# The lower parts of the first expert item's weight units, shared between VectorE and GpSimd

## The chip, the cores and the metric

The kernel runs on one core of one Trainium2 chip. The metric is the device time of one execution in microseconds; lower is better. Before the change the median of three runs was 1578.19 us (1576.83 to 1578.66).

## The reference, cut to what matters

A two-layer encoder trunk over 256 tokens of width 1024, in float32. Each layer has a token mixer and a channel mixer. The channel mixer of the second layer, in which the change lies, is a mixture of experts: eight SwiGLU experts with hidden width 3584, of which each token uses two.

```python
logits = hf @ w_router + b_router
top_v, top_i = lax.top_k(logits, 2)
top_w = jax.nn.softmax(top_v, axis=-1)
for e in range(8):
    out = out + combine[:, e:e + 1] * ((silu(hf @ w_gate[e]) * (hf @ w_up[e])) @ w_down[e])
```

## The kernel before, in words

**Weights as a stream.** All large weights are read from HBM as units of 128 x 2048 float32 (1 MB), in the order in which TensorE uses them. The sync engine (SP) issues one load for each unit (`load`, line 658 issues it) into one of 16 slots; a slot's next load waits until TensorE has used the unit before (`s_used`, a count of used units).

**Products in three parts.** Where accuracy is wanted, a unit is split: ScalarE copies it to a rounded upper part in a ring (line 1001, `s_hi` counts them), and VectorE subtracts that from the raw weights in place, which leaves the lower part (line 1472, `s_lo` counts them). TensorE then computes each product as three matmuls: upper by upper, upper by lower, lower by upper (`product`, lines 1695 to 1697). In the expert phase the upper parts lie in a ring of three buffers, so ScalarE's part of unit k waits until TensorE has used unit k - 3.

**The expert phase.** `SEQUENCE` lists its items: "H" is half of expert 0, with 21 units, "B" an expert with 128 tokens and 42 units, "S" one with 64 tokens and 42 units. H and B use split units and three matmuls, S uses the raw weights and one pass. The order is H, S, H, S, B, S, B, S, and then a loop of S items. The first item, H, does not depend on the router's choice of experts; while it runs, VectorE also works out which expert takes which place (`weights`, `positions`, `by_position`, `overflow`, `overflow_items`, lines 1622 to 1673). SP waits for that list (`s_tab`, set at line 1648) ahead of the first load of the second item.

**Order within an item.** An H item has four groups of hidden columns (512, 512, 512 and 256). A group has gate units, up units and down units; TensorE's order (`item`, from line 2059 on) is gate 0, up 0, gate 1, transposes of hidden 0, up 1, down 0, transposes of hidden 1, and so on. In units of the first item: gate 0 is units 0 and 1, up 0 is 2 and 3, gate 1 is 4 and 5, up 1 is 6 and 7, down 0 is 8 and 9, gate 2 is 10 and 11, up 2 is 12 and 13, down 1 is 14 and 15, gate 3 is 16, up 3 is 17, down 2 is 18 and 19, down 3 is 20. Ahead of each unit TensorE waits for `s_lo`. Between the units VectorE does, in an order written out by hand (`ahead`, lines 1505 to 1509, and the calls after it), the gating (`gate_silu`, line 1479), the hidden product (`hidden`, line 1491) and the lower part of the transposed hidden values (`hidden_lo`, line 1500); these three read one input from PSUM. The lists' functions stand between the splits of units 3 to 12.

**GpSimd.** Its queue holds loads of small parameters, two additions in each mixer (line 726, 128 x 512, both inputs in SBUF), and at its end one load of the last norm's parameters, which waits until the items ahead of the loop are done (lines 732 and 733).

Of the kernel before, what the change touches and what calls it, by code (L numbers as in the profile page):

```python
# [9 lines left out]
F32 = mybir.dt.float32  # L10
F32R = mybir.dt.float32r
I32 = mybir.dt.int32
ALU = mybir.AluOpType
# [24 lines left out]
MOE_BASE = 2 * MIX_UNITS + ITEM_UNITS  # L38
# [23 lines left out]
HALVES = 1 + N_EXP  # L62


OVER, TWICE = 5, 2 * N_EXP
POSITIONS = 8 + OVER

# [174 lines left out]
def build(nc, x, consts, ln_in, w_mix, b_forget, lam_qk, diff_g,  # L242
          ln_mix, ln_ffn, w_router, b_router, w_item, out):
    with ExitStack() as ctx:
# [103 lines left out]
        def w_lo(slot):  # L348
            if slot == SLOTS_A:
                return lo_w[:]  # L350
            return lo_a[:, slot, :] if slot < SLOTS_A else lo_b[:, SLOTS - 1 - slot, :]
# [101 lines left out]
        def sem(name):  # L453
            return ctx.enter_context(nc.semaphore(name))

        s_raw = [sem(f"raw_loaded_{s}") for s in range(SLOTS)]
        s_hi = sem("hi_split")
        s_lo = sem("lo_split")
        s_used = sem("unit_used")
        s_cst = sem("const_loaded")  # L460
        s_par = sem("params_loaded")
# [98 lines left out]
        class Item:  # L560
# [22 lines left out]
            def loads(self, k):  # L583
                n = SLOT_USES[self.at + k]
                return 16 * n if self.turn is None else self.turn * (16 * USES_PER_ITEM) + 16 * n

            def hi_slot(self, k):
                return HI_SLOT[self.at + k]
# [120 lines left out]
        @block.gpsimd  # L709
        def _(pool):  # L710
            pool.dma_start(lamq, lam_qk.rearrange("(o l) m d -> o l m d", o=1).to_broadcast([P, DEPTH, 4, HD])).then_inc(s_par, 16)
            for l in range(DEPTH):
                pool.dma_start(bfc[:, l:l + 1], b_forget[l:l + 1].rearrange("o f -> f o")).then_inc(s_par, 16)
            pool.dma_start(diffg2, diff_g.rearrange("(o l) f -> o l f", o=1).to_broadcast([P, DEPTH, P])).then_inc(s_par, 16)
            pool.dma_start(b_rt, b_router.to_broadcast([P, N_EXP])).then_inc(s_par, 16)
            pool.dma_start(w_rt[:], w_router[0].rearrange("(k p) e -> p k e", p=P)).then_inc(s_par, 16)
            for l in range(DEPTH):


                pool.wait_ge(s_tpl, l * 16 + 8)  # L720
                pool.dma_start(ln_gb[:], ln_mix[l:l + 1].to_broadcast([P, 2, D])).then_inc(s_gb, 16)


                pool.wait_ge(s_gm, l * 6 + 2)
                for t in range(TILES):
                    nc.gpsimd.tensor_tensor(cat[:, t, 0:512], gates[:, t, 0, 0:512], gates[:, t, 1, 0:512], ALU.add).then_inc(s_pch, 1)
                if l == 0:
                    pool.wait_ge(s_lnd, 2)
                    pool.dma_start(ln_gb[:], ln_ffn[l:l + 1].to_broadcast([P, 2, D])).then_inc(s_gb, 16)


            pool.wait_ge(s_used, LOOP_BASE)
            pool.dma_start(ln_gb_last[:], ln_ffn[DEPTH - 1:DEPTH].to_broadcast([P, 2, D])).then_inc(s_gbl, 16)
# [350 lines left out]
        def _(dve):  # L1084
# [379 lines left out]
            def item(it, before=None, split_from=0, lists=None):  # L1464

                def splits(first, last, of=it):
                    for k in range(first, last + 1):
                        if of is None or not of.big:
                            return
                        slot = slot_of(of.at + k)  # L1470
                        dve.wait_ge(s_hi, of.split(k) + 1)
                        nc.vector.tensor_tensor(w_lo(slot), raw(slot), w_hi[:, of.hi_slot(k), :].bitcast(F32),  # L1472
                                                ALU.subtract).then_inc(s_lo, 1)

                def gate_silu(g):
                    dve.wait_ge(s_sig, it.n * 4 + (g + 1))
                    if it.big:
                        n = it.of.width[g]
                        nc.vector.tensor_tensor(sig[:, 0:n], sums(0, n), sig[:, 0:n], ALU.mult).then_inc(s_gs, 1)
                    else:  # L1480
                        n = it.of.width[g] // 2
                        nc.vector.tensor_tensor(sig[:, 0:n], ps[:, 0, 0:n], sig[:, 0:n], ALU.mult).then_inc(s_gs, 1)  # L1482

                def hidden(g):

                    dve.wait_ge(s_used, it.unit(it.of.up[g] + it.of.units[g]))
                    dve.wait_ge(s_gs, it.n * 4 + (g + 1))
                    dve.wait_ge(s_tr, it.n * 4 + g)
                    if it.big:
                        n = it.of.width[g]  # L1490
                        nc.vector.tensor_tensor(hid[:, 0:n], sums(2, n), sig[:, 0:n], ALU.mult).then_inc(s_hd, 1)
                    else:
                        n = it.of.width[g] // 2
                        nc.vector.tensor_tensor(hid[:, 0:n], ps[:, 2, 0:n], sig[:, 0:n], ALU.mult).then_inc(s_hd, 1)

                def hidden_lo(g):
                    if it.big:
                        n = it.of.width[g] // P
                        dve.wait_ge(s_th, it.n * 4 + (g + 1))
                        nc.vector.tensor_tensor(hid_lo[:, 0:n, :].rearrange("p b n -> p (b n)"),  # L1500
                                                sums(6, n * P),
                                                hid_hi[:, 0:n, :].rearrange("p b n -> p (b n)").bitcast(F32), ALU.subtract).then_inc(s_tl, 1)


                ahead = ([5, 6, 8, 10, 11, 14, 15, 16, 18, 19, 22, 26, 30, 34, 36, 38, 41] if it.of is WHOLE else
                         [3, 4, 5, 6, 7, 8, 9, 10, 10, 11, 12, 14, 16, 18, 19, 20, 20])

                def splits_to(m):
                    splits(ahead[m - 1] + 1 if m else 3, ahead[m])

                splits(split_from, 2)
                if before is not None:
                    copy_down_lo(before)
                splits_to(0)
                if lists:
                    lists[0]()
                splits_to(1)
                gate_silu(0)
                if before is not None:
                    add_item(before.n, column(item_cw, before.col))  # L1520
                splits_to(2)
                if lists:
                    lists[1]()
                splits_to(3)
                hidden(0)
                splits_to(4)
                if lists:
                    lists[2]()
                splits_to(5)
                hidden_lo(0)  # L1530
                dve.wait_ge(s_sT, it.n + 1)
                gather_matrix(column(item_rk, it.next_col()), it.x_big())
                if not it.big:

                    dve.wait_ge(s_sTe, it.n + 1)
                    nc.vector.memset(ps[64:128, 4, :], 0.0)
                    nc.vector.memset(ps[0:64, 5, :], 0.0).then_inc(s_zr, 1)
                splits_to(6)
                gate_silu(1)
                splits_to(7)  # L1540
                if lists:
                    lists[3]()
                splits_to(8)
                hidden(1)
                splits_to(9)
                if lists:
                    lists[4]()
                splits_to(10)
                hidden_lo(1)
                splits_to(11)  # L1550
                gate_silu(2)
                splits_to(12)
                hidden(2)
                splits_to(13)
                hidden_lo(2)
                splits_to(14)
                gate_silu(3)
                splits_to(15)
                hidden(3)
                splits_to(16)  # L1560
                hidden_lo(3)
                if it.x_big():
                    tokens_lo(it.n + 1, it.next_banks())
                    splits(0, 2, it.next_split())
# [127 lines left out]
        def _(pe):  # L1692
# [363 lines left out]
            def item(it, before=None):  # L2056

                def project(g, first, bank, second_half=None):
                    units, width = it.of.units[g], it.of.width[g]
                    n, cols = KT // units, min(512, width)  # L2060
                    for u in range(units):
# [9 lines left out]
                        for j in range(n):  # L2071
                            kt = u * n + j
                            if it.big:
                                for b in range(width // cols):
                                    o = j * width + cols * b
                                    ins = product(ps[:, bank + b, 0:cols], x_hi[:, kt, :], x_lo[:, kt, :],
                                                  wh[:, o:o + cols], wl[:, o:o + cols], kt == 0, kt == KT - 1)
                            else:
# [12 lines left out]
                def down(g):  # L2091
# [5 lines left out]
                    for u in range(it.of.units[g]):  # L2097
# [7 lines left out]
                        for j in range(2):  # L2105
                            b = 2 * u + j
                            first, last = g + b == 0, g == 3 and b == blocks - 1
                            for half in range(2):
                                o = 1024 * j + 512 * half
                                if it.big:  # L2110
                                    ins = product(ps[:, 4 + half, :], hid_hi[:, b, :], hid_lo[:, b, :],
                                                  wh[:, o:o + 512], wl[:, o:o + 512], first, last)
                                else:
# [119 lines left out]
```

## Time and profile before

| what | us |
| --- | --- |
| median of 3 runs | 1578.19 |
| lowest and highest run | 1576.83, 1578.66 |
| span of the profiled execution, first to last instruction | 1571.3 |
| TensorE matmuls busy in it | 1488.4 |
| VectorE busy | 870.2 |
| ScalarE busy | 663.2 |
| GpSimd busy | 13.3 |

The page gives the profiled execution's span; a run's time has, beside the span, what lies ahead of the first and behind the last instruction. PE is TensorE, PEld its weight loads, DVE is VectorE, ACT is ScalarE, POOL is GpSimd, SP or SPq is the sync engine and its queue of loads. Busy shares are averages over stages with different limits, so a stage is read from the windows and the timeline of that stage.

### The profile page before, as it was taken

What the parts mean: (1) busy time and instruction counts of PE and PEld (TensorE: products, weight loads), DVE (VectorE), ACT (ScalarE), POOL (GpSimd) and SP (SyncE); (2) the same over time, 40 slices, a digit from 0 to 9 for tenths busy, and PEclk for the clock granted to TensorE, in tenths of its full rate; (3) what the DMA queues carried; (4) which work ended last, traced back from release to release, by engine and by line L of the source; (5) the groups of instructions that cost most, each with busy time, mean ns of one, the idle gap of its engine ahead of it and who ended that gap; (6) DMA issues with size and microseconds to landing.
All of it is one profiled execution on the core that took longest, in us unless ns stands there. A gap on an engine that the chain in (4) does not pass through costs nothing.

```text
span 1571.3 us, 18412 instructions
## 1 busy us (share of the span) xinstructions
PE 1488.4 (95%) x7512; PEld 1056.4 (67%) x7512; DVE 870.2 (55%) x872; ACT 663.2 (42%) x658; POOL 13.3 (1%) x18
## 2 busy tenths in 40 slices
PE   4999999999998999999999999989999999999885
PEld 3987887888887987887753684458863688734222
DVE  5548687555557548687930682069941499510103
ACT  3447664334334347664610560057720477400001
POOL 0000010000000000010000000000000000000000
PEclk9999999999999999998999999999999999999998
DMA  8353264455553353269899999999999999999994
GB/s 305 141 215 121 84 252 163 185 187 187 188 187 144 125 214 121 94 241 380 332 362 425 425 425 425 425 425 425 425 425 424 426 424 426 424 426 425 425 424 182
DMA packets 67011, 473.77 MB, mean 302 GB/s; under 512 B 8064, under 2 KB 8192, under 8 KB 10096
## 3 DMA queue, kind: packets, MB, share of 16 engines
q1 hardware_dynamic: 66096, 467.98, 73.8%
q0 software_dynamic: 832, 4.63, 0.8%
q8 instruction: 59, 0.97, 0.2%
q14 instruction: 24, 0.20, 0.0%
HBM read 471.53 MB, written 1.05 MB: 301 GB/s over the span
## 4 chain that ended last, share of the span: by engine, by line
PE 74%; DVE 11%; DMA 8%; ACT 4%; issue 2%; SPq 1%; DVEq 0%; ACTq 0%
PE ps L1695 17%; PE ps L1696 17%; PE ps L1697 17%; PE ps L2081 12%; DMA raw_b<-in_w_item 7%; PE ps L2115 5%; DVE lo_a L1097 2%; PE ps L2041 2%; DVE lo_b L1472 1%; ACT w_hi L750 1%; SPq L700 1%; PE ps L2088 1%; PE ps L1866 1%; ACT w_hi L1001 1%; DMA raw_a<-in_w_mix 1%
## 5 line engine op out<-in xcount | busy, mean ns | idle before, releaser
L1097 DVE TENSOR_TENSOR lo_a<-raw_a,w_hi 128x2048 fp32r<-128x2048 f32 (+1 forms) x113 | 249.3, 2214 | 146.6 <-ACT w_hi L750 145.7
L1695 PE MATMUL ps<-w_hi,act_hi 128*128 128x512 f32 (+1 forms) x640 | 250.2, 391 | 14.8 <-DVE act_lo L1166 12.0
L750 ACT ACTIVATE w_hi<-raw_a 128x2048 fp32r<-128x2048 f32 (+1 forms) x113 | 208.4, 1851 | 126.4 <-PE ps L1697 120.8
L1697 PE MATMUL ps<-w_hi,act_lo 128*128 128x512 f32 (+1 forms) x640 | 247.0, 386 | 0.0
L1696 PE MATMUL ps<-lo_a,act_hi 128*128 128x512 f32 (+1 forms) x640 | 246.4, 385 | 0.0
L1695 PEld LDWEIGHTS ps<-w_hi,act_hi 128*128 128x128 f32 x640 | 123.1, 192 | 40.6 <-DVE lo_a L1097 8.7
L1472 DVE TENSOR_TENSOR lo_a<-raw_a,w_hi 128x2048 fp32r<-128x2048 f32 x60 | 136.7, 2289 | 20.8 <-ACT w_hi L1001 20.3
L1695 PE MATMUL ps<-w_hi,x_hi 128*128 128x512 f32 (+1 forms) x352 | 136.4, 387 | 7.0 <-DVE lo_b L1472 5.9
L2081 PE MATMUL ps<-raw_b,x_small 128*64 128x512 f32 (+1 forms) x712 | 136.6, 533 | 6.3 <-DMA raw_b<-in_w_item 6.2
L1472 DVE TENSOR_TENSOR lo_b<-raw_b,w_hi 128x2048 fp32r<-128x2048 f32 x55 | 125.1, 2287 | 31.0 <-ACT w_hi L1001 30.7
L1697 PEld LDWEIGHTS ps<-w_hi,act_lo 128*128 128x128 f32 x640 | 122.6, 192 | 23.8
L1696 PEld LDWEIGHTS ps<-lo_a,act_hi 128*128 128x128 f32 x640 | 123.1, 192 | 22.2
L1697 PE MATMUL ps<-w_hi,x_lo 128*128 128x512 f32 (+1 forms) x352 | 134.3, 381 | 0.0
L1001 ACT ACTIVATE w_hi<-raw_a 128x2048 fp32r<-128x2048 f32 x60 | 114.8, 1917 | 43.9 <-PE ps L1697 42.4
L1001 ACT ACTIVATE w_hi<-raw_b 128x2048 fp32r<-128x2048 f32 x55 | 105.8, 1923 | 47.4 <-PE ps L1697 42.7
L1020 ACT ACTIVATE hidT<-ps 128x512 f32<-128x512 f32 (+1 forms) x20 | 10.9, 545 | 265.9 <-PE ps L2088 265.9
L2081 PEld LDWEIGHTS ps<-raw_b,x_small 128*64 128x64 f32 x712 | 49.3, 137 | 85.7 <-issue 65.5
L2081 PE MATMUL ps<-raw_a,x_small 128*64 128x512 f32 (+1 forms) x480 | 99.3, 560 | 4.0 <-DMA raw_a<-in_w_item 4.0
L1482 DVE TENSOR_TENSOR sig<-ps,sig 128x512 f32<-128x512 f32 (+1 forms) x20 | 12.4, 618 | 163.7 <-ACT sig L1012 163.7
L1695 PEld LDWEIGHTS ps<-w_hi,x_hi 128*128 128x128 f32 x352 | 66.6, 189 | 24.0 <-issue 8.5
L2081 PEld LDWEIGHTS ps<-raw_a,x_small 128*64 128x64 f32 x480 | 32.9, 137 | 63.8 <-issue 50.2
L1697 PEld LDWEIGHTS ps<-w_hi,x_lo 128*128 128x128 f32 x352 | 66.4, 189 | 13.2
(266 smaller groups left out, 2152.4 us busy)
## 6 DMA issues: line engine op xcount, KB each, us to landing
raw_a<-in_w_item SPq DMA_DIRECT2D x189, 1024.0 KB, 16.8
raw_b<-in_w_item SPq DMA_DIRECT2D x168, 1024.0 KB, 21.4
raw_a<-in_w_mix SPq DMA_DIRECT2D x60, 1024.0 KB, 4.9
raw_w<-in_w_item SPq DMA_DIRECT2D x21, 1024.0 KB, 21.3
raw_a<-in_w_mix SPq DMA_DIRECT2D x8, 512.0 KB, 3.5
ln_gb<-in_ln_mix POOLq DMA_DIRECT2D x2, 1024.0 KB, 4.7
cst<-in_consts SPq DMA_DIRECT2D x1, 1206.5 KB, 19.8
h<-in_x SPq DMA_DIRECT2D x2, 512.0 KB, 7.6
```

The lines of the kernel that those rows point to most:

```text
L700: sp.dma_start(raw(slot), w_item[bass.ds(e + 1, 1), k].rearrange("a p n -> p (a n)")).then_inc(s_raw[slot], 16)
L750: nc.scalar.activation(w_upper(g)[:, 0:n], raw(slot)[:, 0:n], ACT.Copy).then_inc(s_hi, 1)
L1001: nc.scalar.activation(w_hi[:, of.hi_slot(k), :], raw(slot), ACT.Copy).then_inc(s_hi, 1)
L1097: nc.vector.tensor_tensor(w_lo(slot)[:, 0:n], raw(slot)[:, 0:n], w_upper(g)[:, 0:n].bitcast(F32), ALU.subtract).then_inc(s_lo, 1)
L1472: nc.vector.tensor_tensor(w_lo(slot), raw(slot), w_hi[:, of.hi_slot(k), :].bitcast(F32), ALU.subtract).then_inc(s_lo, 1)
L1695: nc.tensor.matmul(dst, xh, wh, start=start, stop=False)
L1696: nc.tensor.matmul(dst, xh, wl, start=False, stop=False)
L1697: return nc.tensor.matmul(dst, xl, wh, start=False, stop=stop)
L1866: ins = nc.tensor.matmul(ps[:, heads_bank(g), hh * width:(hh + 1) * width], wT[:, turned_bank(g, r) - 6, hh, :], v_sb[:, r, v0:v0 + width] ...
L2041: ins = nc.tensor.matmul(ps[:, banks[b], j * width:(j + 1) * width], h[:, t, o:o + P], gath[:, t, 0:width], start=(t == 0), stop=(t == TIL ...
L2081: ins = nc.tensor.matmul(ps[64 * b:64 * b + 64, bank, 0:width // 2], x_small[:, kt, :], raw(slot)[:, o:o + width // 2], start=kt == 0, sto ...
L2115: ins = nc.tensor.matmul(ps[64 * half:64 * half + 64, 4 + half, :], hidT[:, b % (blocks // 2), a:a + 64], raw(slot)[:, o:o + 512], start=f ...
```

## The change

In the first item, for units 3 to 20, VectorE subtracts only the first 1536 columns, and GpSimd, in a loop of its own, waits for the unit's upper part and subtracts the last 512. A new semaphore, `s_lo_end`, counts GpSimd's parts. TensorE waits for `s_lo` at the start of a unit as before, and for `s_lo_end` ahead of the first matmul that reads column 1536 or later. All other items are as before.

```diff
+SHARED_UNITS = list(range(MOE_BASE + 3, ITEM_AT[1]))
+SHARED_AT = 1536
...
+        s_lo_end = sem("lo_split_end")
...
+            def lo_ahead(self, k):
+
+                return SHARED_AT if self.at + k in SHARED_UNITS else 2048
+
...
+            for g in SHARED_UNITS:
+                slot = slot_of(g)
+                pool.wait_ge(s_hi, SPLIT_INDEX[g] + 1)
+                nc.gpsimd.tensor_tensor(w_lo(slot)[:, SHARED_AT:2048], raw(slot)[:, SHARED_AT:2048],
+                                        w_hi[:, HI_SLOT[g], SHARED_AT:2048].bitcast(F32), ALU.subtract).then_inc(s_lo_end, 1)
 
             pool.wait_ge(s_used, LOOP_BASE)
...
                         dve.wait_ge(s_hi, of.split(k) + 1)
-                        nc.vector.tensor_tensor(w_lo(slot), raw(slot), w_hi[:, of.hi_slot(k), :].bitcast(F32),
-                                                ALU.subtract).then_inc(s_lo, 1)
+                        n = it.lo_ahead(k) if of is it else 2048
+                        nc.vector.tensor_tensor(w_lo(slot)[:, 0:n], raw(slot)[:, 0:n],
+                                                w_hi[:, of.hi_slot(k), 0:n].bitcast(F32), ALU.subtract).then_inc(s_lo, 1)
...
                                     o = j * width + cols * b
+                                    if o == it.lo_ahead(k):
+                                        pe.wait_ge(s_lo_end, SHARED_UNITS.index(it.at + k) + 1)
...
                                 o = 1024 * j + 512 * half
                                 if it.big:
+                                    if o == it.lo_ahead(k):
+                                        pe.wait_ge(s_lo_end, SHARED_UNITS.index(it.at + k) + 1)
```

## Rows read from the trace of the kernel before

**Rows 1.** The page: span, and DMA busy tenths in 40 slices.

```profile
span 1571.3 us, 18412 instructions
...
DMA  8353264455553353269899999999999999999994
```

**Rows 2.** Windows: stretch, length, busy us (instructions) by engine, PEclk, DMA share, GB/s.

```profile
738.00:790.00 52.00, 49.95 (x245) 40.73 (x245) 49.91 (x54) 37.27 (x26) 0.00 (x0) 1.00 0.88 340
752.00:756.00 4.00, 4.00 (x19) 3.30 (x18) 3.93 (x5) 2.44 (x3) 0.00 (x0) 1.00 0.03 12
764.00:792.00 28.00, 27.74 (x148) 23.43 (x147) 26.63 (x22) 17.70 (x13) 0.00 (x0) 1.00 0.95 357
796.00:808.00 12.00, 12.00 (x58) 6.18 (x57) 1.97 (x4) 2.07 (x4) 0.00 (x0) 1.00 0.81 301
808.00:1535.00 727.00, 703.52 (x3465) 410.45 (x3464) 333.12 (x258) 253.92 (x203) 0.57 (x1) 1.00 1.01 425
```

**Rows 3.** Chain of waits, in order of time: start us, us, what.

```profile
767.83 2.21 DVE lo_b L1472
...
1507.47 27.52 DMA raw_b<-in_w_item
```

**Rows 4.** SP's waits, 690 to 900 us: total us, times, longest.

```profile
SPq L658 <- PE ps L1697: 93.7, 28, 15.2
...
SPq L548 <- DVE itab L1648: 6.4, 1, 6.4
```

**Rows 5.** Timeline, TensorE: start us, us, instruction; the four gaps in the first item.

```profile
743.71 0.39 PE L1697 MATMUL ps<-w_hi,x_lo 128*128 128x512 f32 x1
744.24 0.50 PE L1695 MATMUL ps<-w_hi,x_hi 128*128 128x512 f32 x1
...
749.59 0.39 PE L1697 MATMUL ps<-w_hi,x_lo 128*128 128x512 f32 x1
750.55 0.66 PE L2088 MATMUL ps<-cst,hid 128*128 128x128 f32 x4 [0.58 <-DVE hid L1491]
...
762.20 0.39 PE L1697 MATMUL ps<-w_hi,hid_lo 128*128 128x512 f32 x1
763.65 0.66 PE L2088 MATMUL ps<-cst,hid 128*128 128x128 f32 x4 [1.07 <-DVE hid L1491]
...
769.44 0.39 PE L1697 MATMUL ps<-w_hi,x_lo 128*128 128x512 f32 x1
770.08 0.50 PE L1695 MATMUL ps<-w_hi,x_hi 128*128 128x512 f32 x1 [0.26 <-DVE lo_b L1472]
```

**Rows 6.** VectorE's groups, 737 to 794 us; last, line 1097, 206 to 212 us.

```profile
L1472 DVE TENSOR_TENSOR lo_a<-raw_a,w_hi 128x2048 fp32r<-128x2048 f32 x9 | 20.6, 2292 | 2.8 <-ACT w_hi L1001 2.6
...
L1491 DVE TENSOR_TENSOR hid<-ps,sig 128x512 f32<-128x512 f32 x3 | 2.1, 686 | 0.0
L1500 DVE TENSOR_TENSOR hid_lo<-ps,hid_hi 128x512 fp32r<-128x512 f32 x3 | 2.0, 683 | 0.0
L1479 DVE TENSOR_TENSOR sig<-ps,sig 128x512 f32<-128x512 f32 x3 | 2.0, 682 | 0.0
...
L1097 DVE TENSOR_TENSOR lo_a<-raw_a,w_hi x2: 1224/1224/1224, 206.2 to 209.9; 128x1024 fp32r<-128x1024 f32 x2
```

**Rows 7.** GpSimd's additions (ns min/median/max), and the timeline around the first two.

```profile
L726 POOL TENSOR_TENSOR cat<-gates x4: 1314/1818/2321, 208.7 to 679.6; 128x512 f32<-128x512 f32 x4
...
208.74 3.59 POOL L726 TENSOR_TENSOR cat<-gates 128x512 f32<-128x512 f32 x2 [7.89 <-DVE gates L1328]
...
209.94 1.22 DVE L1097 TENSOR_TENSOR lo_a<-raw_a,w_hi 128x1024 fp32r<-128x1024 f32 x1 [1.28 <-ACT w_hi L750]
211.08 1.27 DVE L1328 TENSOR_TENSOR gates<-gates,ps 128x512 f32<-128x512 f32 x2
```

**Rows 8.** Timeline: unit 19 of the first item, VectorE's split and TensorE's first matmul.

```profile
786.75 2.29 DVE L1472 TENSOR_TENSOR lo_a<-raw_a,w_hi 128x2048 fp32r<-128x2048 f32 x1 [0.41 <-ACT w_hi L1001]
...
790.17 0.39 PE L1695 MATMUL ps<-w_hi,hid_hi 128*128 128x512 f32 x1
```

## The prediction

> **What bounds the kernel now.** I read the page first, for the span and the DMA slices [rows 1]: 1571.3 us from first to last instruction, and from the middle of the run on the DMA engines are 90% busy or more in every slice. That is the expert phase, which streams 1 MB units through 16 slots. Then I cut the phase into windows [rows 2]. From 808 to 1535 us the DMA share is 1.01 at 425 GB/s without a break, so the end of the kernel is the moment at which this stream starts to run full, plus a fixed number of bytes. The chain of waits says the same: late in the run its long pieces are landings of weights, 27.52 us for one [rows 3]. Ahead of 808 us the stream is not full: 0.88 over most of the first item (738 to 790), 0.95 from 764 to 792, 0.81 from 796 to 808 [rows 2]. The sync queue's waits say why [rows 4]: its loads wait for TensorE to give a slot back (93.7 us in 28 waits, 690 to 900 us), and once, for 6.4 us, for VectorE's list of experts, which falls into the hole of 752 to 756 (share 0.03) [rows 2]. The list wait holds only units 21 onwards, and from 764 us on the loads follow TensorE's slots again. So what TensorE gains or loses in the first item moves the start of the full stream, and the end of the kernel, by the same amount; a list that is ready sooner gives nothing of its own.
>
> In the first item TensorE should run one matmul each 0.23 us. The timeline shows four places where it does not [rows 5]: from 743.71 to the next matmul at 744.24, 749.59 to 750.55, 762.20 to 763.65, and 769.44 to 770.08. Less 0.23 each, that is 0.30 + 0.73 + 1.22 + 0.41 = 2.66 us. In all four VectorE is late: with the gated half (first), with the hidden product (second, third), with a lower part (fourth). The rest of TensorE's waits there are satisfied: 52.00 - 49.95 = 2.05 us idle in 738 to 790 [rows 2], the four gaps less what the modelled end of a matmul hides of them. VectorE is busy 49.91 of those 52.00 us. The chain of waits runs through its splits up to 767.83 [rows 3].
>
> **The change part by part.** Removed: 512 of 2048 columns in VectorE's subtraction for 18 units (3 to 20). It takes 2.29 us for 2048 columns and 1.22 for 1024 [rows 6], so 1.04 ns a column and 0.53 us less for each.
>
> Added on GpSimd: 18 subtractions of 128x512. After the second mixer's additions it has nothing until its last load of norm parameters, which waits for the loop anyway, so nothing of its own is late behind them. The trace has no subtraction there, but four additions with two SBUF inputs of the same size, 1.31 us at best and 2.32 at worst [rows 7]. I take these, since inputs and columns are the same.
>
> Added on TensorE: 18 waits, in front of the last quarter of a unit, 9 of 12 matmuls in (2.06 us after its start; in the two narrow units also three quarters in). Satisfied waits cost nothing visible above. An unsatisfied one holds TensorE, and behind it the slot, the next load and ScalarE's upper part, which waits for the unit three before.
>
> If the two engines did not disturb one another, all would be well: GpSimd's 1.31 us is shorter than VectorE's 1.76, and its piece is needed 2.06 us later. At 750.55 two shortened splits (units 5 and 6, 1.06 us) cover the 0.73; at 763.65 six (units 5 to 10, 3.2 us) cover 1.22, and units 11 and 12 come on top for the last. All four gaps would go: 2.66 us gained.
>
> The rows speak against that. In the first mixer two additions run back to back on GpSimd from 208.74 and end at 212.33 [rows 7]. The first takes 1.3 us. From 209.94 to 211.16 VectorE runs a split, which has both inputs in SBUF [rows 7], and the second addition takes 2.32 us instead of 1.31; it ends 1.17 us after VectorE's split did. It has waited for nearly all of that split. The next VectorE instructions, which read one input from PSUM, take their usual 1.27 us for two, beside GpSimd [rows 7]. So a GpSimd instruction and a VectorE instruction with two SBUF inputs follow one another. Whether VectorE waits too when GpSimd came first, no row shows: its split there took 1.22 us as elsewhere, but started only as the first addition ended. The Trainium skill (SBUF — State Buffer, section "Who interferes with whom") states that a VectorE instruction with two SBUF inputs contends with a GpSimd instruction that reads SBUF, and that issue order decides who blocks. The trace agrees for GpSimd's side (2.32 against 1.31 us); by that rule the held case below is the right one, and without it the free one, with its 2.66 us gain.
>
> The held case, up to unit 19 (17 units; the twentieth comes after the gather and has time). VectorE ended unit 19's split at 789.04 and TensorE began that unit at 790.17 [rows 8], a margin of 1.0 us after 0.1 of signalling. Removed from VectorE: 17 x 0.53 = 9.0 us. Added to the same queue in effect: 17 x 1.17 = 19.9 us. Beside VectorE's PSUM instructions GpSimd runs for nothing: 2.1 + 2.0 + 2.0 = 6.1 us [rows 6]. It may also run in VectorE's idle 52.00 - 49.91 = 2.1 us [rows 2]. 19.9 - 9.0 - 6.1 - 2.1 = 2.7 us, less the margin: 1.7 us later. That is with perfect packing. With half of the PSUM cover it is 4.8. With GpSimd's full 1.31 us a piece (22.3) and three quarters of the cover (4.6) it is 22.3 - 9.0 - 4.6 - 2.1 - 1.0 = 5.6. If VectorE is never held and only GpSimd waits, the budget is the same 2.7 us, but the last piece is due 2.06 us after the unit's start, so about 0 to 3 us late. I take 3 us: held, and three quarters of the cover (1.7 + 1.5 = 3.2), since GpSimd is always a piece behind and so mostly ready when a PSUM instruction comes, while some pieces fall on the lists' small instructions.
>
> TensorE's granted clock was 1.00 (its 2.4 GHz level) in all windows of the item [rows 2]; I cost it at nothing, as the stalls stay near those of before. ScalarE is busy 37.27 of 52.00 us and has room.
>
> The profile's span is 1571.3 us, the median of the runs 1578.19, 6.9 us more, which lie outside the first and last instruction or between executions. I add the sum to the median: 1578.19 + 3 = 1581.2 us, 0.19% slower. About 0.2% (3.16 us) is what a measurement of this kernel can tell from no change.
>
> **The rivals.** (1) Free running: the two engines hardly disturb one another when the pieces are this short, and the four gaps close: 1578.19 - 2.66 = 1575.5 us, faster by 0.17%. For it: GpSimd has a piece's time to spare per unit, and VectorE is the late engine in all four gaps. Against it: the 2.32 us. It decides as soon as GpSimd's piece costs the pair less than the 0.53 us that it takes off VectorE plus the cover, (9.0 + 6.1 + 2.1 + 1.0) / 17 = 1.07 us a piece; at a hold of 0.9 us the change is already a gain. (2) GpSimd starves behind the lists: between 762 and 768 us VectorE runs splits and list instructions end to end, all from SBUF. If GpSimd gets nothing until a PSUM instruction comes, TensorE stands at the three-quarter wait of units 10 and 11; a wait of 3 to 4 us there on top of the 3 gives 1584 to 1585 us, slower by 0.4%. For it: VectorE's next instruction is always queued. Against it: each link of the lists leaves a small gap. (3) It hardly matters: the added hold eats the 2.66 us about evenly, 1578 us. The code does what it says: each wait falls on the column where the unit's last quarter starts, in wide and narrow units, and only the first item's units are listed, so I give no chance to a change without effect.
>
> **How the numbers follow.** Held, 3 us late: 0.50, of which 0.22 goes beyond 0.2%. Free: 0.20, of which 0.08 beyond 0.2%, since some of VectorE's earliness may also take off small delays that I do not count. Starved: 0.12, all slower. Even: 0.18, all within. Slower: 0.22 + 0.12 = 0.34. Faster: 0.08. Same: 0.58. The range reaches from the free case, 1575.4, to the held case with 1.31 us pieces, 1578.19 + 5.6 = 1583.8; the starved case and a gain beyond 2.8 us are left out. The held case's own range is 1579.9 to 1583.8.
>
> **What would show it.** Held: VectorE's 1536-column splits recorded at clearly more than 1.76 us, or started late behind GpSimd; GpSimd's pieces at more than 1.31 us, often near 2.5; TensorE's gaps in the item above 2.66 us in sum, some of them in mid-unit, released by GpSimd; the full stream beginning after 808 us. Free: splits at 1.76, pieces at 1.31, the four gaps gone, unit 20 some 2.7 us sooner. Starved: one long mid-unit gap near 765 us. My forecast is wrong if the gaps shrink while GpSimd's pieces stretch (the cover was larger than I counted), or if TensorE's shift in the item does not come out at the end (then the stream was not bound to slots ahead of 808 us).

## The result and the profile after

The change made the kernel slower by 0.22%: the ratio to the kernel before is 1.0022, with a 95% interval of 1.0016 to 1.0029, about 3.5 us. The medians of 16 runs each are 1580.47 us after and 1576.01 us before. The forecast was 3 us slower. One slow execution, 1893.76 us, one of 12 of the reordered kernel below, is left out of its ratio.

The first item itself is the sharper measure. I take it from the first product of the first item to the first product of the second. First the timeline of TensorE in the kernel before, at these two places (start us, us, instruction):

```profile
732.94 0.48 PE L1695 MATMUL ps<-w_hi,x_hi 128*128 128x512 f32 x1
...
799.55 3.65 PE L2081 MATMUL ps<-raw_a,x_small 128*64 128x512 f32 x16
```

And the timeline of TensorE in the kernel after: the same two places, and between them the six waits of over 0.3 us (in brackets how long, and for whom). They answer to the four of [rows 5].

```profile
738.59 0.47 PE L1710 MATMUL ps<-w_hi,x_hi 128*128 128x512 f32 x1
...
750.76 0.50 PE L1710 MATMUL ps<-w_hi,x_hi 128*128 128x512 f32 x1 [1.02 <-DVE sig L1494]
...
757.41 0.66 PE L2105 MATMUL ps<-cst,hid 128*128 128x128 f32 x4 [0.91 <-DVE hid L1506]
...
764.23 0.47 PE L1710 MATMUL ps<-w_hi,hid_hi 128*128 128x512 f32 x1 [0.45 <-DVE hid_lo L1515]
...
772.02 0.65 PE L2105 MATMUL ps<-cst,hid 128*128 128x128 f32 x4 [2.06 <-DVE hid L1506]
...
778.49 0.50 PE L1710 MATMUL ps<-w_hi,x_hi 128*128 128x512 f32 x1 [0.31 <-DVE lo_b L1487]
...
790.19 0.66 PE L2105 MATMUL ps<-cst,hid 128*128 128x128 f32 x4 [0.30 <-DVE hid L1506]
...
808.57 3.65 PE L2098 MATMUL ps<-raw_a,x_small 128*64 128x512 f32 x16
```

The item took 66.61 us before and 69.98 after, 3.37 us more. Counted from start to start as in the prediction, less 0.23 us each, the gaps are 1.18 + 1.07 + 0.61 + 2.21 + 0.47 + 0.46 = 6.00 us, where they were 2.66: 3.34 us more. So the item's loss is these gaps. In all six TensorE waits for VectorE, at the start of a unit or of the transposes; it waited for GpSimd's part nowhere.

Why VectorE was late is seen in its own timeline in the kernel after, at the first list function, with GpSimd's pieces (its subtractions of the last 512 columns) below it:

```profile
743.63 1.76 DVE L1487 TENSOR_TENSOR lo_a<-raw_a,w_hi 128x1536 fp32r<-128x1536 f32 x1 [1.24 <-ACT w_hi L1015]
745.31 1.26 DVE L1641 TENSOR_SCALAR rt<-rt 128x2 f32<-128x2 f32 x1
...
746.80 1.00 DVE L1643 TENSOR_TENSOR rt<-rt 128x2 f32<-128x2 f32 x1
...
750.03 0.68 DVE L1494 TENSOR_TENSOR sig<-ps,sig 128x512 f32<-128x512 f32 x1
750.63 2.38 DVE L1487 TENSOR_TENSOR lo_a<-raw_a,w_hi 128x1536 fp32r<-128x1536 f32 x1
752.93 1.25 DVE L1650 SCALAR_TENSOR_TENSOR rt<-rt,cst 128x8 f32<-128x8 f32 x1
```

GpSimd (x2: two pieces, merged into one line):

```profile
743.68 4.11 POOL L743 TENSOR_TENSOR lo_a<-raw_a,w_hi 128x512 fp32r<-128x512 f32 x2 [58.99 <-ACT w_hi L1015]
...
750.12 1.28 POOL L743 TENSOR_TENSOR lo_a<-raw_a,w_hi 128x512 fp32r<-128x512 f32 x1 [2.33 <-ACT w_hi L1015]
```

A split of 1536 columns takes 1.76 us. GpSimd's first piece, released at the same moment, waits for that split; when the split is over the piece runs, and VectorE's next instruction, two columns wide, takes 1.26 us in place of 0.16: it is held. The same again for the second piece: 1.00 us. At 750.03 VectorE reads PSUM, and there it takes its usual 0.68 us while a piece runs beside it in 1.28 us; the split that follows then has to wait for the rest of the piece and takes 2.38 us.

From the item's end on nothing that shows in the time changed. The windows of the kernel after, for 808 to 1535 us (columns as in [rows 2]):

```profile
808.00:1535.00 727.00, 705.16 (x3449) 410.38 (x3449) 334.58 (x259) 254.53 (x204) 0.57 (x1) 1.00 1.01 423
```

From the end of the item to the end of the span it is 771.75 us before (1571.3 - 799.55) and 772.03 after (1580.6 - 808.57). The two profiled spans differ by 9.3 us and not by 3.4 because the item also began 5.65 us later; that part does not belong to the change, since the item's start lies between 732.94 and 738.59 us in all profiled executions of all kernels here, the kernel before among them (737.44 in a second execution).

### The profile page after: what moved, and what is told of

It is laid out like the page before. It is cut to its first block, busy times and chain, and to the rows that moved or that the text cites. A ratio compares the mean times of both kernels' runs of the same rounds, so it can differ in the third digit from the quotient of the medians.

```text
span 1580.6 us, 18430 instructions
## 1 busy us (share of the span) xinstructions
PE 1491.4 (94%) x7512; PEld 1058.9 (67%) x7512; DVE 873.4 (55%) x872; ACT 663.1 (42%) x658; POOL 48.5 (3%) x36
## 4 chain that ended last, share of the span: by engine, by line
PE 74%; DVE 12%; DMA 6%; ACT 3%; SPq 3%; issue 2%; DVEq 0%; ACTq 0%
PE ps L1710 17%; PE ps L1711 17%; PE ps L1712 16%; PE ps L2098 12%; PE ps L2134 5%; DMA raw_b<-in_w_item 3%; PE ps L2056 2%; DVE lo_a L1111 2%; SPq L708 2%; DMA raw_w<-in_w_item 2%; DVE lo_b L1487 1%; ACT w_hi L764 1%; PE ps L2105 1%; PE ps L1881 1%; DVE lo_a L1487 1%
## 5 line engine op out<-in xcount | busy, mean ns | idle before, releaser
L1111 DVE TENSOR_TENSOR lo_a<-raw_a,w_hi 128x2048 fp32r<-128x2048 f32 (+1 forms) x113 | 249.3, 2213 | 149.2 <-ACT w_hi L764 148.3
L1487 DVE TENSOR_TENSOR lo_a<-raw_a,w_hi 128x2048 fp32r<-128x2048 f32 (+1 forms) x60 | 135.0, 2263 | 20.9 <-ACT w_hi L1015 20.3
L1487 DVE TENSOR_TENSOR lo_b<-raw_b,w_hi 128x2048 fp32r<-128x2048 f32 (+1 forms) x55 | 123.5, 2258 | 30.8 <-ACT w_hi L1015 30.6
```

The costliest lines, as they stand in the source:

```text
L1111: nc.vector.tensor_tensor(w_lo(slot)[:, 0:n], raw(slot)[:, 0:n], w_upper(g)[:, 0:n].bitcast(F32), ALU.subtract).then_inc(s_lo, 1)
L1487: nc.vector.tensor_tensor(w_lo(slot)[:, 0:n], raw(slot)[:, 0:n], w_hi[:, of.hi_slot(k), 0:n].bitcast(F32), ALU.subtract).then_inc(s_lo, 1)
```

## The experiments

The theory: a GpSimd piece that reads SBUF and a VectorE instruction that reads SBUF on both inputs exclude one another, whoever starts second waits, and what VectorE loses in this way is more than the 0.53 us a unit that it is relieved of. The rivals: the new waits on TensorE cost; the place or form of the narrower splits costs; any GpSimd instruction disturbs, a writing one too; only GpSimd is ever held. This is what the nine runs gave:

| kernel | item, us | item's end to span's end, us | ratio to before (95%) |
| --- | --- | --- | --- |
| before, twice | 66.61, 66.63 | 771.75, 771.83 | 1 |
| after, twice | 69.98, 69.97 | 772.03, 772.45 | 1.0022 (1.0016 to 1.0029) |
| no pieces | 63.66 | 771.81 | 0.9981 (0.9971 to 0.9990) |
| fill in place of subtraction | 63.66 | 771.92 | 0.9976 (0.9967 to 0.9986) |
| pieces on top of full splits | 74.01 | 771.29 | 1.0047 (1.0030 to 1.0064) |
| 256 columns | 67.30 | 771.39 | 1.0005 (0.9993 to 1.0016) |
| units 13 to 20 only | 67.24 | 771.60 | 1.0009 (1.0000 to 1.0019) |
| reordered | 65.15 | 772.05 | 0.9993 (0.9982 to 1.0004) |
| reordered again | 64.61 | 772.33 | 0.9983 (0.9973 to 0.9993) |

The third column stays within some 1.2 us while the item moves by 10: what the item gains or loses reaches the end of the kernel, to about 1 us.

**No pieces.** Does anything but GpSimd's pieces cost?

```diff
-            for g in SHARED_UNITS:
...
-                                    if o == it.lo_ahead(k):
-                                        pe.wait_ge(s_lo_end, SHARED_UNITS.index(it.at + k) + 1)
...
-                                                  wh[:, o:o + cols], wl[:, o:o + cols], kt == 0, kt == KT - 1)
+                                                  wh[:, o:o + cols], (wh if o >= it.lo_ahead(k) else wl)[:, o:o + cols], kt == 0, kt == KT - 1)
...
```

> GpSimd's 18 pieces and TensorE's waits for them are taken out; VectorE still makes only 1536 columns. In place of the missing lower parts TensorE reads the upper part again, so this part of the first item's products is left wrong. The first item (first product to the first product of the second item) took 66.6 us before and 70.0 after. Held theory (a GpSimd piece and a VectorE instruction with SBUF inputs exclude one another): with nobody to exclude, the four gaps of before close, splits take 1.76 us, the item 64.0 us, the kernel 0.17% faster than before. Rival (the narrower splits or their place in the order cost, not GpSimd): the item stays near 70 us.

Measured: an item of 63.66 us, no gap above 0.3 us left, and 0.19% faster. Its timeline on VectorE at the first list function, beside the one above:

```profile
740.77 1.76 DVE L1482 TENSOR_TENSOR lo_a<-raw_a,w_hi 128x1536 fp32r<-128x1536 f32 x1 [1.24 <-ACT w_hi L1010]
742.45 0.16 DVE L1636 TENSOR_SCALAR rt<-rt 128x2 f32<-128x2 f32 x1
...
742.85 0.16 DVE L1638 TENSOR_TENSOR rt<-rt 128x2 f32<-128x2 f32 x1
```

The narrower splits alone give what they should: the whole 2.66 us and 0.3 more. The rest of the change costs 69.98 - 63.66 = 6.32 us. VectorE has the same 56 instructions in both kernels from unit 3's split to the end of the item, so they can be compared one by one: 16 of them take longer beside the pieces, eight by 1.09 to 1.10 us, one by 0.84, seven by 0.43 to 0.63, 13.1 us in all.

**Fill in place of subtraction.** The waits and a piece of the same width stay, but the piece only writes. All pieces write one spare tile, so each waits for the piece before; unit 20 is not shared here.

```diff
-SHARED_UNITS = list(range(MOE_BASE + 3, ITEM_AT[1]))
+SHARED_UNITS = list(range(MOE_BASE + 3, ITEM_AT[1] - 1))
...
-                nc.gpsimd.tensor_tensor(w_lo(slot)[:, SHARED_AT:2048], raw(slot)[:, SHARED_AT:2048],
-                                        w_hi[:, HI_SLOT[g], SHARED_AT:2048].bitcast(F32), ALU.subtract).then_inc(s_lo_end, 1)
+                if g > SHARED_UNITS[0]:
+                    pool.wait_ge(s_lo_end, g - SHARED_UNITS[0])
+                nc.gpsimd.memset(spare[:], 0.0).then_inc(s_lo_end, 1)
...
```

> GpSimd fills a spare tile of 512 columns with zeros in place of each subtraction (17 pieces), TensorE's waits for it stay, VectorE makes 1536 columns; the last quarter's lower part is left out (TensorE reads the upper part again). Held theory, narrow form (it is GpSimd's reads of SBUF that exclude): no split stretches beyond 1.76 us, the item takes about 64.0 us as without pieces. Rival 1 (any GpSimd instruction that touches SBUF excludes): splits and small list instructions stretch by the fill's length, the item is at 65 to 70 us. Rival 2 (TensorE's 17 extra waits cost): the item is above 64.5 us although VectorE runs at its own pace.

Measured: 63.66 us, the same as without pieces. The timeline shows a fill and a split side by side, neither longer than alone:

```profile
744.43 0.53 POOL L746 MEMSET spare<- 128x512 f32 x1 [2.19 <-ACT w_hi L1017]
...
744.48 1.76 DVE L1489 TENSOR_TENSOR lo_a<-raw_a,w_hi 128x1536 fp32r<-128x1536 f32 x1
```

So the 17 waits on TensorE cost nothing, and none of the 17 fills held VectorE: of its instructions in the item only unit 20's split takes longer than without pieces, and that one is of full width here. (No fill fell beside a TENSOR_SCALAR.) A fill is shorter than a subtraction (0.53 against 1.28 us), but had it held anything, the split at 744.48 would show it. The pieces of the next run write the same spare tile and do hold, so what holds is not the writing but the pieces' reading, and the arithmetic that comes with it, which no run here separates from it.

**Pieces on top of full splits.** The cost without the relief. Here too each piece waits for the one before and unit 20 is not shared.

```diff
-                        n = it.lo_ahead(k) if of is it else 2048
+                        n = 2048
...
-                nc.gpsimd.tensor_tensor(w_lo(slot)[:, SHARED_AT:2048], raw(slot)[:, SHARED_AT:2048],
+                if g > SHARED_UNITS[0]:
+                    pool.wait_ge(s_lo_end, g - SHARED_UNITS[0])
+                nc.gpsimd.tensor_tensor(spare[:], w_hi[:, HI_SLOT[g], SHARED_AT:2048].bitcast(F32),
                                         w_hi[:, HI_SLOT[g], SHARED_AT:2048].bitcast(F32), ALU.subtract).then_inc(s_lo_end, 1)
...
```

> VectorE makes all 2048 columns as before; GpSimd subtracts the last 512 columns of the upper part from themselves into a spare tile (17 pieces, nobody needs the result), and TensorE waits for them. Held theory: the pieces' hold comes on top of before without the 0.53 us relief: 17 x 1.17 - 6.1 - 2.1 - 1.0 = 10.7 us, an item of 77 us (75 to 79), kernel 0.6 to 0.7% slower; splits recorded at 2.8 to 3.5 us. Rival (VectorE is never held and only GpSimd waits; or the loss came from where the last quarter is made): VectorE's splits stay at 2.29 us and the item at 66.6 to 70 us.

Measured: 74.01 us, 7.4 more than before, and the held splits at 2.5 to 3.1 us (VectorE's timeline):

```profile
785.04 2.52 DVE L1490 TENSOR_TENSOR lo_b<-raw_b,w_hi 128x2048 fp32r<-128x2048 f32 x1
787.49 3.12 DVE L1490 TENSOR_TENSOR lo_a<-raw_a,w_hi 128x2048 fp32r<-128x2048 f32 x1
```

The direction and the held splits are the theory's; only GpSimd waiting is ruled out. The size was missed (10.7 expected). A piece that reads one tile twice is shorter, 1.04 us alone, and no instruction of VectorE was held by more than 0.85; with that in place of 1.17 the same sum is 17 x 0.85 - 9.2 = 5.3 us. The 17 held instructions add up to 9.7 us. A part of the loss is no wait at all: after a stall from 768.44 to 771.16 TensorE's matmuls followed at 0.43 us instead of 0.23 for some 2.7 us, the windows of that stretch show the granted clock at its 1.2 GHz level, and that took 1.3 us. The two together, 6.6 us, leave 0.8 of the 7.4 open. TensorE's timeline at the stall, and the window behind it (columns as in [rows 2]):

```profile
768.44 0.39 PE L1715 MATMUL ps<-w_hi,hid_lo 128*128 128x512 f32 x1
771.16 1.04 PE L2108 MATMUL ps<-cst,hid 128*128 128x128 f32 x4 [2.33 <-DVE hid L1509]
```

```profile
772.00:774.00 2.00, 2.00 (x6) 1.61 (x6) 2.00 (x1) 0.60 (x1) 0.00 (x0) 0.50 0.98 414
```

**256 columns.** Half the share.

```diff
-SHARED_AT = 1536
+SHARED_AT = 1792
...
-                                    if o == it.lo_ahead(k):
+                                    if o <= it.lo_ahead(k) < o + cols:
...
```

> The share is 256 columns instead of 512. Held theory: a piece holds some 0.6 to 0.75 us (an estimate from 1.17 us for 512 columns, between half and a little more), VectorE saves 0.27 us each: 17 x (0.33 to 0.48) - 6.1 - 2.1 - 1.0 = -3.6 to -1.0 us, so the hold is covered and the item takes 64.5 to 66.6 us, kernel level with before or up to 0.13% faster. Rival (each piece costs VectorE its whole length whatever lies beside it): 17 x 0.4 = 6.8 us later, an item above 70 us. Rival (no hold): 65 us and splits at 2.02 us, none stretched.

Measured: 67.30 us, 0.7 more than before, and level with it in time; I had expected a small gain. VectorE's timeline shows the hold at 0.55 us (0.71 in place of 0.16):

```profile
744.32 0.71 DVE L1641 TENSOR_SCALAR rt<-rt 128x2 f32<-128x2 f32 x1
...
745.26 0.63 DVE L1643 TENSOR_TENSOR rt<-rt 128x2 f32<-128x2 f32 x1
```

Half the columns, half the hold: 1.10 and 0.55 us, so 2.1 ns a column with no fixed part to speak of, against 1.04 ns a column that VectorE is relieved of. Over the item the held time is 4.5 us and the relief 18 x 0.27 = 4.9, about even. But 3.7 us of the held time fall among the splits of units 3 to 12, whose relief is 2.7, and that is where TensorE's gaps are: 0.78, 0.88, 1.27 and 0.44 us, 3.37 in all. (3.7 - 2.7 = 1.0 us of added work there, 0.7 of added gaps.) My sum used the PSUM instructions of the whole item as cover; only a part of them lies in the stretch that decides.

**Units 13 to 20 only.** The pieces where VectorE has no lists to make.

```diff
-SHARED_UNITS = list(range(MOE_BASE + 3, ITEM_AT[1]))
+SHARED_UNITS = list(range(MOE_BASE + 13, ITEM_AT[1]))
```

> Only units 13 to 20 are shared, those after the lists. Held theory: VectorE has no list work there and some idle time, and no gap of before lies behind unit 12; 8 x (1.17 - 0.53) = 5.1 us of added hold against 3 x 0.68 + 3 x 0.42 = 3.3 us of instructions that read PSUM, up to 2.1 us idle and the 1.0 us margin: the item stays at 66.6 us (66.3 to 67.1), the kernel level with before, although the pieces stretch splits there too. Rival (each piece costs its share of the 3.4 us): 8/18 of it, 1.5 us, an item of 68.1 us.

Measured: 67.24 us, a little above what I gave. The four gaps of before are there unchanged (2.65 us), and one of 0.46 us is new, the last of the six of after (TensorE's timeline):

```profile
784.82 0.66 PE L2105 MATMUL ps<-cst,hid 128*128 128x128 f32 x4 [0.31 <-DVE hid L1506]
```

Eight of eighteen pieces cost 0.6 us by themselves. That the other ten carry the rest of the 3.4 follows if the two parts add up; no run has those ten alone.

**Reordered.** A version without GpSimd, to use what the gaps show: VectorE is late because list work stands ahead of work that TensorE waits for.

```diff
-                splits_to(0)
                 if lists:
                     lists[0]()
+                splits_to(0)
...
                 if lists:
+                    hidden(0)
                     lists[1]()
...
-                if lists:
-                    lists[3]()
...
-                if lists:
-                    lists[4]()
...
                 splits_to(16)
+                if lists:
+                    lists[3]()
+                    lists[4]()
                 hidden_lo(3)
```

> The kernel before, with no GpSimd pieces; only VectorE's order in the first item changes: the first list function goes ahead of unit 3's split, the first hidden product ahead of the second list function, and the two overflow functions (2.9 us, needed only by the loop) behind the last hidden product, where VectorE waits for ScalarE. If the 2.66 us of gaps are VectorE's lateness alone, all four go: item 63.7 to 64.5 us, kernel 0.13 to 0.18% faster than before, as without pieces. Rival: the later list for the loads, or splits that come late in the new order, give part of it back: item 65 to 66.5 us, no measurable gain.

Measured: 65.15 us, the rival's range and not mine. The four gaps of before are gone, but two new ones of 0.70 and 0.37 us stand where hidden_lo(0) and hidden(1) now come late (TensorE's timeline). The gain of 1.46 us can't be told in the time of the whole kernel.

```profile
762.20 0.47 PE L1696 MATMUL ps<-w_hi,hid_hi 128*128 128x512 f32 x1 [0.53 <-DVE hid_lo L1500]
...
768.14 0.65 PE L2089 MATMUL ps<-cst,hid 128*128 128x128 f32 x4 [0.21 <-DVE hid L1491]
```

**Reordered again.** Both moved as well. For the first item VectorE's order is then this (`lists[3]` and `lists[4]` come last, as in the reordered kernel):

```python
                 if lists:
                     lists[0]()
                     splits(3, 4)
                     gate_silu(0)
                     lists[1]()
                     splits(5, 5)
                     hidden(0)
                     splits(6, 7)
                     hidden_lo(0)
                     lists[2]()
                     splits(8, 9)
                     gate_silu(1)
                     hidden(1)
                     splits(10, 12)
                     hidden_lo(1)
                     gather_next()
...
```

> As the reordered kernel (item 65.15 us, two gaps left: 0.70 us for the hidden values' lower part ahead of unit 8, 0.37 us for the second hidden product), with both moved: the second list function into the wait ahead of unit 5's split, hidden_lo(0) ahead of the third list function, the second hidden product ahead of unit 10's split, and the next item's gather matrix behind hidden_lo(1). If VectorE's lateness is all that is left, the item falls to 63.7 to 64.2 us, as without pieces (63.66), and the kernel is 0.12 to 0.2% faster than before. Rival: the gaps only move, to the splits of units 8 to 12 that now come later: item 64.8 us or more and no measurable gain.

Measured: 64.61 us and 0.9983 (0.9973 to 0.9993): faster than before by 0.17%, with the time as expected and the item 0.4 us above what I gave. The item lies between my range and the rival's: the rival's gap came at one place, 0.87 us at the split of unit 8, behind the third list function (TensorE's timeline):

```profile
756.95 0.39 PE L1711 MATMUL ps<-w_hi,x_lo 128*128 128x512 f32 x1
758.05 0.47 PE L1709 MATMUL ps<-w_hi,hid_hi 128*128 128x512 f32 x1 [0.71 <-DVE lo_b L1472]
```

This version is faster than both kernels, and gives no work to another engine.

**Before and after once more**, for the spread between executions.

> The kernel before, once more, for the spread of the first item's length between executions: 66.6 us, within 0.2 us, whatever the time of the whole run does, since all of its waits lie inside the core. If it strays by more than 0.5 us, differences of 1 us between the other runs' items say little.

> The changed kernel once more: an item of 70.0 us. The order in which GpSimd and VectorE ask for SBUF may fall differently, so within 0.5 us; from the item's end to the end of the run 771 to 772.5 us, as in every run so far.

Measured: 66.63 and 69.97 us. The item repeats to 0.02 us, so the differences of 0.5 us above can be read.

## Why the prediction was right, point by point

- **The bound.** That the end follows the first item one to one held in all nine runs, to about 1 us (third column). The stream runs full, at a DMA share of 1.01, some 8.4 us after the item's end in both kernels: from 808 us before, from 817 after. (One reading of mine was too broad: the last slice of the page's DMA row is 4 tenths, not 9.) The list for the loads came later after the change (written 23.3 us into the item, 21.0 before) and cost nothing that can be seen in that column.
- **The relief.** 0.53 us a unit: a split takes 1.76 us where it is not held. Without pieces the four gaps closed, 2.95 us against the 2.66 of the free case.
- **The held case.** The rows of before showed only GpSimd waiting, and I took VectorE to wait too. It does: eight of its instructions by 1.09 to 1.10 us, splits and list instructions alike. The Trainium skill (SBUF — State Buffer, section "Who interferes with whom") was right that issue order decides: the split at 743.63 makes the piece wait (two pieces take 4.11 us there, one alone takes 1.28), and the piece then makes the next instruction wait (1.26 us in place of 0.16).
- **The sum.** Forecast: 19.9 us of pieces, less 4.6 of PSUM cover and 2.1 of idle time, is 13.2 us on VectorE's queue; measured 13.1. Less 9.0 of relief and 1.0 of margin the forecast was 3.2; the item lost 3.37 and the kernel about 3.5. That the totals agree is in part luck. A piece holds for 1.10 and not 1.17 us, and 17 x 1.10 - 13.1 = 5.6 us of it was covered where I had 6.7; the two differences cancel. And the sum closes at unit 19, where nothing was late: in the kernel after, its split ended at 797.53, 1.66 us before TensorE came to it at 799.19 (1.13 before the change). The time was lost earlier, up to unit 12, where VectorE was held for 8.4 us and relieved of 10 x 0.53 = 5.3; of the 3.34 us of added gaps all but the last 0.46 lie there. VectorE's split of unit 19 and TensorE's first matmul of it:

```profile
795.77 1.76 DVE L1487 TENSOR_TENSOR lo_a<-raw_a,w_hi 128x1536 fp32r<-128x1536 f32 x1
...
799.19 0.39 PE L1710 MATMUL ps<-w_hi,hid_hi 128*128 128x512 f32 x1
```

- **The tipping point.** I put it at 1.07 us a piece of 512 columns. The 256-column run corrects it: at 0.55 us, with 0.27 us of relief, there was still no gain. Cover was counted over the item, and it has to be counted where the gaps are.
- **Rival 2, starving.** It did not come. GpSimd's waiting piece is let in as soon as the running VectorE instruction ends, ahead of the next one in VectorE's queue, even a 0.16 us one. (My reading that VectorE has only SBUF work from 762 to 768 us was wrong: the hidden product at 762.91 reads PSUM.)
- **What failed.** "Some of them in mid-unit, released by GpSimd": none was. GpSimd's part was always there in time; its price was paid by VectorE.
- **The chances.** Beyond 0.2% slower got 0.34 and the level case 0.58; the measured ratio lies at the edge between them.

## What to carry to other kernels

Moving elementwise work from VectorE to GpSimd doesn't give VectorE its time back if both read SBUF on two inputs: here a column cost VectorE up to 2.1 ns in waiting, 1.4 on average over the item (13.1 us for 18 x 512 columns), and saved it 1.04. Ask what the two engines read, not only how busy they are: in these runs GpSimd's pieces held none of VectorE's instructions that read PSUM, and pieces that only write held nothing. Where a busy engine is late at a few known points, look first at the order of its queue: moving what nobody waits for behind what somebody waits for took 2.0 us off the item here, and needs no other engine.

## What the runs showed of the hardware that was not expected

- An instruction of one tensor input is held as well, so the theory's "on both inputs" is too narrow: the two-column TENSOR_SCALAR of line 1641 took 1.26 us beside a piece and 0.16 without. The RECIPROCAL after it ran in 0.17, in a moment for which the rows don't show whether a piece held SBUF.
- A VectorE instruction that comes first loses nothing itself, and where the next one reads PSUM and VectorE then idles until the piece is done, VectorE loses nothing at all. Two of GpSimd's last pieces in the kernel after took 5.74 us together, and VectorE's splits beside them their plain 1.76, the PSUM reads behind them 0.42 (GpSimd, then VectorE):

```profile
795.82 5.74 POOL L743 TENSOR_TENSOR lo_a<-raw_a,w_hi 128x512 fp32r<-128x512 f32 x2 [2.36 <-ACT w_hi L1015]
```

```profile
795.77 1.76 DVE L1487 TENSOR_TENSOR lo_a<-raw_a,w_hi 128x1536 fp32r<-128x1536 f32 x1
797.45 0.42 DVE L1494 TENSOR_TENSOR sig<-ps,sig 128x256 f32<-128x256 f32 x1
798.65 1.76 DVE L1487 TENSOR_TENSOR lo_a<-raw_a,w_hi 128x1536 fp32r<-128x1536 f32 x1 [0.79 <-ACT w_hi L1015]
800.33 0.42 DVE L1506 TENSOR_TENSOR hid<-ps,sig 128x256 f32<-128x256 f32 x1
```

- TensorE's granted clock fell to its 1.2 GHz level (0.50 from 772 to 774 us) behind a stall of 2.5 us in the run with pieces on top of full splits, and stayed at 1.00 behind one of 2.2 us in the kernel after, in both its executions. What decides it stays open.
